# Diagonal copies moved from VectorE to ScalarE, row sums of the RMS norm moved the other way, and later token-row transposes, in a gated DeltaNet layer

### Which function is being tuned?

```python
def gdn_scan(q, k, v, g, beta, s0):
    ...
    a_mat = jnp.einsum('bchid,bchjd->bchij', kb, kc) * jnp.exp(jnp.where(strict, seg, -jnp.inf))
    sys_mat = (jnp.eye(GDN_CHUNK, dtype=jnp.float32) + a_mat.astype(jnp.float32))
    rhs = jnp.concatenate([vc * bc, kb * jnp.exp(gc)[..., None]], axis=-1).astype(jnp.float32)
    sol = lax.linalg.triangular_solve(sys_mat, rhs, left_side=True, lower=True, unit_diagonal=True).astype(q.dtype)
    ...
    def step(s, inp):
        u_c, w_c, qk_c, qd_c, kd_c, gl_c = inp
        v_new = u_c - jnp.einsum('bhid,bhde->bhie', w_c, s)
        o_c = jnp.einsum('bhid,bhde->bhie', qd_c, s) + jnp.einsum('bhij,bhje->bhie', qk_c, v_new)
        s_new = gl_c[..., None, None] * s + jnp.einsum('bhjd,bhje->bhde', kd_c, v_new)
        return s_new.astype(s.dtype), o_c
    ...

def gdn_mixer(h, s0_f, s0_b, w_in, conv_w, dt_bias, a_log, norm_w, w_out):
    proj = h @ w_in
    qkv = jax.nn.silu(dwconv1d_centred(proj[..., :GDN_QKV], conv_w))
    ...
    q = jnp.repeat(l2_normalize(q) * (GDN_HEAD_K ** -0.5), rep, axis=2)
    k = jnp.repeat(l2_normalize(k), rep, axis=2)
    g = -jnp.exp(a_log) * jax.nn.softplus(a_raw + dt_bias)
    beta = jax.nn.sigmoid(b_raw)
    o_f, s_f = gdn_scan(q, k, v, g[:, :, 0], beta[:, :, 0], s0_f)
    o_b, s_b = gdn_scan(flip_seq(q), flip_seq(k), flip_seq(v), flip_seq(g[:, :, 1]), flip_seq(beta[:, :, 1]), s0_b)
    o = rms_norm(o_f + flip_seq(o_b), norm_w) * jax.nn.silu(z)
    return o.reshape(bsz, seqlen, GDN_V) @ w_out, s_f, s_b
```

### What was edited?

The diagonal blocks of the third chunk, which VectorE copied into `Dg` (`last_diagonals`), are now copied by ScalarE (`diagonals(…, 2)`), after `negated(3)` in the head groups. For the norm, ScalarE squared each head with a sum alongside and added the epsilon; now it squares a chunk in one instruction, and VectorE sums the squares and adds the epsilon (`spread`), at three places of its order. GpSimd clears the padding of `Dg` before the third chunk's products. In the input projection the gate tiles use four PSUM banks in turn, the first of them waits for all convolutions, and the transposes of the first group's values and keys come some blocks later. The renaming of one semaphore list is left out.

```diff
--- before.py
+++ after.py
...
@@ -1544,7 +1544,7 @@
                 act.wait_ge(g_kkb, 1)
             elif i and c == LAT2:
                 if i > 1:
-                    act.wait_ge(g_sq, 3 * i - 3)
+                    act.wait_ge(g_sum, 3 * i - 3)
             elif i:
                 act.wait_ge(g_qk, 3 * i)
             act.activation(kq_of(i, c).rearrange("p k t n -> p (k t n)"), ps[:, KQ_BANK, :], ACT.Copy).then_inc(g_kqs, 1)
@@ -1555,8 +1555,6 @@
                 act.wait_ge(g_n, 1)
             elif i > 1 and c == LAT2:
                 act.wait_ge(g_yt, 3 * i - 3)
-            elif i and c == CTX:
-                act.wait_ge(g_n, 3 * i)
             act.activation(ge_of(i, c), ps[:, SEG_BANK[c], :], ACT.Exp).then_inc(g_e, 1)
 
         def diagonals(act, i, c):
@@ -1570,17 +1568,6 @@
                     N[q, :, q].rearrange("p (d m) n -> p d m n", d=2)[:, :, 4 * c:4 * c + 4, :], ACT.Copy)
             a.then_inc(g_dg, 1)
 
-        def last_diagonals(dve, i):
-            dve.wait_ge(g_n, 3 * i + 3)
-            if i:
-                dve.wait_ge(g_o5, 2 * i)
-                dve.wait_ge(g_dga, i)
-            for b in range(4):
-                q = slice(32 * b, 32 * b + 32)
-                a = dve.tensor_copy(Dg[q, :, 0:NM].rearrange("p n (d m) -> p d m n", d=2)[:, :, 8:12, :],
-                                    N[q, :, q].rearrange("p (d m) n -> p d m n", d=2)[:, :, 8:12, :])
-            chain(dve, a)
-
         def keep_values(act, i, c, bank):
             if c == CTX:
                 act.wait_ge(g_vt, 3 * i + 3)
@@ -1588,7 +1575,7 @@
 
         def keep_keys(act, i):
             act.wait_ge(g_kt, 3 * i + 3)
-            act.activation(ktok(i)[:, 0:2, :], ps[:, 3, :].rearrange("p (c n) -> p c n", c=2), ACT.Copy)
+            act.activation(ktok(i)[:, 0:2, :], ps[:, 3 if i else 7, :].rearrange("p (c n) -> p c n", c=2), ACT.Copy)
             act.activation(ktok(i)[:, 2, :], ps[:, 0 if i else 4, 0:256], ACT.Copy).then_inc(g_ktok, 1)
 
         def entry_exp(act, i, c, d, bank):
@@ -1644,12 +1631,9 @@
 
                 def squared(c):
                     act.wait_ge(g_om, 3 * i + c + 1)
-                    for h in range(4):
-                        a = act.activation(sqo[:, h * P:(h + 1) * P], ps[:, OUT_BANK[c], h * P:(h + 1) * P], ACT.Square,
-                                           scale=P ** -0.5, accum_out=ss[:, c, 0, h:h + 1])
-                    a.then_inc(g_sq, 1)
-                    act.wait_ge(g_sq, 3 * i + c + 1)
-                    act.activation(ss[:, c, 1, :], ss[:, c, 0, :], ACT.Identity, bias=eps[:, 1:2]).then_inc(g_ss, 1)
+                    if i or c:
+                        act.wait_ge(g_sum, 3 * i + c)
+                    act.activation(sqo[:, :], ps[:, OUT_BANK[c], :], ACT.Square).then_inc(g_sq, 1)
 
                 if more:
                     diagonals(act, i + 1, 1)
@@ -1659,6 +1643,8 @@
                 values(0)
                 negated(2)
                 negated(3)
+                if more:
+                    diagonals(act, i + 1, 2)
                 values(2)
                 negated(4)
                 negated(5)
@@ -1785,12 +1771,11 @@
                     weighted_products(pool, i + 1, 0)
                     weighted_products(pool, i + 1, 1)
                     decay_rows(pool, i + 1, 2)
-                    weighted_products(pool, i + 1, 2)
-                strengths(i)
-                if more:
                     pool.wait_ge(g_o5, 2 * i + 2)
                     pool.wait_ge(g_dga, i + 1)
                     pool.memset(Dg[:, :, NM:TRI], 0.0).then_inc(g_pad, 1)
+                    weighted_products(pool, i + 1, 2)
+                strengths(i)
                 if i == 0:
                     row_keys(0)
                 state_keys(i)
@@ -1834,7 +1819,7 @@
 
         def lanes(dve, i):
 
-            dve.wait_ge(g_dg, 2 * i + 2)
+            dve.wait_ge(g_dg, 3 * i + 3)
             dve.wait_ge(g_pad, i + 1)
             if i == 0:
                 dve.wait_ge(tri_ready, 1)
@@ -1913,6 +1898,12 @@
                     dve.wait_ge(g_st, 4 * i + 1 + d)
                     dve.wait_ge(g_sd, 2 * i + d + 1)
                     dve.tensor_tensor(S1[:, d, :], S1[:, d, :], ps[:, ADD_BANK[2 + d], :], ALU.add).then_inc(g_s1, 1)
+
+            def spread(i, c):
+                dve.wait_ge(g_sq, 3 * i + c + 1)
+                dve.tensor_reduce(ss[:, c, 0, :], h4(sqo[:, :]), AX_X, ALU.add).then_inc(g_sum, 1)
+                dve.wait_ge(g_sum, 3 * i + c + 1)
+                dve.tensor_scalar(ss[:, c, 1, :], ss[:, c, 0, :], 1.0 / P, RMS_EPS, ALU.mult, ALU.add).then_inc(g_ss, 1)
 
             def normed(i, c):
                 dve.wait_ge(g_rs, 3 * i + c + 1)
@@ -1942,7 +1933,6 @@
                 level_128(i)
                 if more:
                     matrices(dve, i + 1, 2)
-                    last_diagonals(dve, i + 1)
                 values(i, 1)
                 if more:
                     lanes(dve, i + 1)
@@ -1953,14 +1943,17 @@
                 new_state(i)
                 if more:
                     eliminate(dve, 8, 13)
+                spread(i, CTX)
                 values(i, 5)
                 normed(i, CTX)
                 if more:
                     eliminate(dve, 14, 19)
+                spread(i, LAT1)
                 gated_out(i, CTX)
                 if more:
                     eliminate(dve, 20, 22)
                 normed(i, LAT1)
+                spread(i, LAT2)
                 if more:
                     eliminate(dve, 23, 25)
                 gated_out(i, LAT1)
@@ -2037,7 +2030,7 @@
 
             def gate_tile(t):
                 act.wait_ge(blk_done, gin_block(t))
-                act.activation(proj[:, t, :], ps[:, t % 3, 0:TOK], ACT.Silu).then_inc(gate_done, 1)
+                act.activation(proj[:, t, :], ps[:, t % 4, 0:TOK], ACT.Silu).then_inc(gate_done, 1)
 
             def l2_square(t):
                 act.wait_ge(conv_silu, 2 + CONV_1 + t + 1)
@@ -2097,11 +2090,13 @@
                     decay_exp(act, 0, 2)
                 if s == 35:
                     diagonals(act, 0, 1)
-                if s == 40:
+                if s == 36:
+                    diagonals(act, 0, 2)
+                if s == 46:
                     keep_values(act, 0, 0, 4)
                     keep_values(act, 0, 1, 5)
-                    keep_values(act, 0, 2, 3)
-                if s == 43:
+                    keep_values(act, 0, 2, 6)
+                if s == 47:
                     keep_keys(act, 0)
                 if s == 48:
                     decay_exp(act, 1, 0)
@@ -2181,7 +2176,6 @@
                     matrices(dve, 0, 0)
             matrices(dve, 0, 1)
             matrices(dve, 0, 2)
-            last_diagonals(dve, 0)
             lanes(dve, 0)
             eliminate(dve, 1, TRI - 2)
             blocks_out(dve)
@@ -2241,11 +2235,11 @@
                 if 0 <= t < CONV_T:
                     pe.wait_ge(conv_done, DONE_1 + t + 1)
                 if t == CONV_T:
-                    pe.wait_ge(conv_done, 2 * DONE_1 - 1)
+                    pe.wait_ge(conv_done, 2 * DONE_1)
                     pe.sem_inc(gate_done, 4)
                 if t >= CONV_T:
-                    pe.wait_ge(gate_done, 20 + t - CONV_T + 2)
-                block(s, (t % 4 if t < CONV_T else t % 3) if s else 4)
+                    pe.wait_ge(gate_done, 20 + t - CONV_T + 1)
+                block(s, t % 4 if s else 4)
                 if s == 4:
                     pe.wait_ge(pick_set, 1)
                     pe.wait_ge(dt_abs, 2)
@@ -2279,26 +2273,26 @@
                     turned(pe, 0, 1)
                 if s == 34:
                     turned(pe, 0, 2)
-                if s == 38:
-                    pe.wait_ge(conv_done, 2 * DONE_1)
+                if s == 43:
                     value_rows(pe, 0, 0, 4)
                     value_rows(pe, 0, 1, 5)
-                    value_rows(pe, 0, 2, 3)
-                if s == 41:
+                if s == 45:
+                    pe.wait_ge(g_ud, 1)
+                    pe.wait_ge(g_td, 1)
+                    value_rows(pe, 0, 2, 6)
+                    key_rows(pe, 0, 0, 7, 0)
+                    key_rows(pe, 0, 1, 7, 256)
+                if s == 46:
                     pe.wait_ge(g_vtok, 3)
-                    key_rows(pe, 0, 0, 3, 0)
-                    key_rows(pe, 0, 1, 3, 256)
                     key_rows(pe, 0, 2, 4, 0)
-                if s == 46:
+                if s == 47:
+                    segments(pe, 1, 0)
+                    entry_decay(pe, 0, LAT1, 0, 6)
+                if s == 48:
                     pe.wait_ge(g_ktok, 1)
                     products(pe, 1, 0)
-                if s == 47:
-                    segments(pe, 1, 0)
-                if s == 48:
+                    entry_decay(pe, 0, LAT1, 1, 7)
                     turned(pe, 1, 0)
-                    pe.wait_ge(g_td, 1)
-                    entry_decay(pe, 0, LAT1, 0, 6)
```

(5 more changed lines are left out.)

### Where does the old version spend its time?

How to read it: one execution, slowest core, us unless ns; L and a number is a source line. 1 busy time by engine, 2 the same in 40 slices (tenths; PEclk the granted TensorE clock), 3 DMA queues, 4 the chain that set the end, 5 groups by cost and what they waited for, 6 DMA issues and landing times.

```text
span 1823.2 us, 31905 instructions
## 1 busy us (share of the span) xinstructions
PE 1638.6 (90%) x11815; PEld 1502.5 (82%) x11815; DVE 901.5 (49%) x1751; ACT 711.5 (39%) x1186; POOL 892.5 (49%) x502
## 2 busy tenths in 40 slices
PE   4999979999696999989699999989887969999895
PEld 2999976777494999989499989788777958999895
DVE  1433014555426677712652438388773247777324
ACT  2444332222533444422365554445434334444222
POOL 1555436553252555555145455676652534555451
PEclk9999988999897999989899999999888989999998
DMA  8333325777131333433232323000012322334330
GB/s 319 104 127 127 104 81 189 271 261 270 63 116 57 111 125 126 140 109 105 81 104 93 104 87 111 13 25 24 2 59 82 116 69 89 124 125 135 112 107 35
DMA packets 54959, 205.12 MB, mean 113 GB/s; under 512 B 6096, under 2 KB 6096, under 8 KB 54352
## 3 DMA queue, kind: packets, MB, share of 16 engines
q1 hardware_dynamic: 54864, 203.80, 32.9%
HBM read 196.44 MB, written 7.34 MB: 112 GB/s over the span
## 4 chain that ended last, share of the span: by engine, by line
PE 50%; issue 25%; POOL 12%; DVE 8%; DMA 3%; ACT 2%; POOLq 0%; SPq 0%; DVEq 0%; ACTq 0%; PEldq 0%
POOL wlo L289 12%; PE ps L325 7%; PE ps L326 7%; PE ps L327 7%; PE ps L2206 3%; PE ps L2208 3%; PE ps L2207 3%; DMA raw<-w_ada_in 2%; PE ps L365 2%; PE ps L931 1%; PE ps L932 1%; PE ps L1429 1%; PE ps L966 1%; PE ps L1327 1%; PE ps L954 1%
## 5 line engine op out<-in xcount | busy, mean ns | idle before, releaser
L289 POOL TENSOR_TENSOR wlo<-raw,whi 128x1024 fp32r<-128x1024 f32 (+1 forms) x201 | 510.5, 2541 | 560.3 <-ACT whi L277 560.3
L277 ACT ACTIVATE whi<-raw 128x1024 fp32r<-128x1024 f32 (+1 forms) x250 | 274.6, 1101 | 619.4 <-PE ps L327 495.6
L325 PE MATMUL ps<-hhi,whi 128*128 128x384 f32 x1096 | 373.5, 341 | 38.9 <-DVE hlo L430 34.8
L326 PE MATMUL ps<-hlo,whi 128*128 128x384 f32 x1096 | 370.3, 338 | 0.0
L327 PE MATMUL ps<-hhi,wlo 128*128 128x384 f32 x1096 | 370.0, 338 | 0.0
L325 PEld LDWEIGHTS ps<-hhi,whi 128*128 128x128 f32 x1096 | 208.2, 190 | 47.6 <-issue 31.4
L635 DVE SCALAR_TENSOR_TENSOR evac<-ps,vec,evac 128x189 f32<-128x189 f32 (+3 forms) x440 | 166.4, 412 | 99.0 <-ACT evac L589 69.4
L326 PEld LDWEIGHTS ps<-hlo,whi 128*128 128x128 f32 x1096 | 209.0, 191 | 0.0
L327 PEld LDWEIGHTS ps<-hhi,wlo 128*128 128x128 f32 x1096 | 208.7, 190 | 0.0
L571 DVE SCALAR_TENSOR_TENSOR xr<-xr,evac 128x384 f32 x32 | 73.2, 2288 | 266.7 <-ACT evac L559 266.7
L2002 POOL TENSOR_TENSOR wlo<-raw,whi 128x1024 fp32r<-128x1024 f32 x49 | 118.1, 2411 | 144.8 <-ACT whi L277 144.8
(11 more groups left out here) (285 smaller groups left out, 2904.2 us busy)
## 6 DMA issues: line engine op xcount, KB each, us to landing
raw<-w_in_in SPq DMA_DIRECT2D x98, 512.0 KB, 3.3
raw<-w_ada_in SPq DMA_DIRECT2D x96, 512.0 KB, 5.5
raw<-w_up_in SPq DMA_DIRECT2D x88, 512.0 KB, 3.3
raw<-w_down_in SPq DMA_DIRECT2D x32, 704.0 KB, 4.1
raw<-w_out_in SPq DMA_DIRECT2D x32, 512.0 KB, 3.3
s<-s_ssd_in SPq DMA_DIRECT2D x8, 256.0 KB, 6.5
o_ssd_out<-st_sb SPq DMA_DIRECT2D x8, 256.0 KB, 3.5
S<-s_gdn_in SPq DMA_DIRECT2D x4, 512.0 KB, 3.3
```

The source lines that it names most:

```text
L277: act.activation(whi[:, s.mod(SPL), 0:p.kt * P], raw[:, b.mod(RAW), 0:p.kt * P], ACT.Copy).then_inc(hi_ready, 1)
L289: pool.tensor_tensor(wlo[:, s.mod(SPL), 0:p.kt * P], raw[:, b.mod(RAW), 0:p.kt * P], whi[:, s.mod(SPL), 0:p.kt * P].bitcast(F32), ALU.subt ...
L325: pe.matmul(out, a, rhi[:, r, :], start=(r == 0), stop=False)
L326: pe.matmul(out, a, rlo[:, r, :], start=False, stop=False)
```

### How long did it take before?

| | |
|---|---|
| median of 3 runs | 1823.98 us (1820.54 to 1824.96) |
| profiled execution, its own time | 1824.96 us |
| its span in the trace | 1823.2 us |
| TensorE busy | 1638.6 us (90%) |
| VectorE busy | 901.5 us (49%) |
| ScalarE busy | 711.5 us (39%) |
| GpSimd busy | 892.5 us (49%) |
| 1100 to 1157 us (gate blocks): TensorE / VectorE / ScalarE busy | 57.0 / 34.5 / 21.2 us of 57 |
| 1225 to 1287 us (a head group): TensorE / VectorE / ScalarE busy | 55.4 / 51.4 / 29.6 us of 62 |
| mean granted TensorE clock in these two | 1.00 / 0.94 |

### What happened to the run time?

The kernel now needs 1.3% more time.

The changed kernel took 1845.38 us, median of 4 runs (1845.02 to 1849.07), against 1822.31 us for the kernel before on the same chip (4 runs). The ratio is 1.013, with a 95% interval of 1.011 to 1.015: 23 us slower. Forecast were 1830 us, with a range to 1837.

A forecast was written before the change was run, and what follows sets the result against it. It took VectorE to bound the head groups and TensorE the gate blocks. Terms: 4.5 (three groups) - 0.5 (squares) + 1.5 + 3.5 - 2 (projection) = +7 us, 1831 us; expected 1830 us, range 1821 to 1837.

The forecast's parts named there:

- the 2.62 us near the end: Second head group: VectorE's only idle time, spent waiting for TensorE's last transpose; otherwise its elimination is the longest strand.
- The moved copies: Head groups: ScalarE's copies follow its negations, so the diagonals' transpose starts 0.9 us later, about 2 in the first group.
- The sums on VectorE: Head groups: three sums over 128x512, about 0.8 us each with the small second step, 2.4 us a group.
- 2.6 us of slack: End of a head group: VectorE's idle time before the last transpose, set against the growth of the group.
- the 1.2 it carried on with: Head groups: growth of about 1.2 us per group, more in the first, 4.5 us for three groups.
- shorter squares: Last head group: ScalarE's shorter squares give back 0.5 us.
- The projection: Input projection: +1.5 us for the last convolution, +3.5 us after block 46, about 2 us given back.
- block 46: Projection: after it TensorE waits for a split, a gate tile and three copies, +3.5 us.
- the last convolution: Projection: the first gate block waits for it about 3.4 us, later waits absorb about half, +1.5 us.
- The way to end faster: Three head groups: early ScalarE copies and sums in gaps keep about 2.5 us each, 1817 us; chance of faster 0.13.
- the 4.3 us saved there: Head groups: VectorE sheds four copies of 1.08 us per group; the saving was forecast to turn into a wait.

### Why was the prediction wrong?

The direction was right and the size was not: forecast were 7 us slower, and it is 23.

**The main cause.** The moved clearing on GpSimd, together with the diagonal copies moved to ScalarE, makes some 13 of the 23 us: with both put back the kernel took 1831.84 us, 9.8 us more than the kernel before on the same chip, where the changed kernel takes 23.1 us more. The ratios are 1.0054 (1.0031 to 1.0078) and 1.0130 (1.011 to 1.015). The clearing alone, put into the kernel before, cost 7.5 us (1.0041, 1.0029 to 1.0053). It takes 0.3 us itself, but waits for ScalarE's copies into `F` and now stands ahead of the third chunk's products and of the strengths, GpSimd's scaling of `F`. Strengths end 4.7 us later in the second group, VectorE waits 2.7 us for them in each of three groups, and TensorE waits 2.79 us for VectorE in the second and third, and 0.81 us in the first.

**The step that failed: the move on GpSimd was given no term at all.** The prediction named VectorE, ScalarE and TensorE. It never asked what the clearing waits for and what now stands behind it, though the diff shows both and the trace of before shows the slot: strengths ran from 1237.27 to 1240.75 us, VectorE took them up at 1242.77, and the clearing came last. There was about 2 us of slack, and the move used 4.7. VectorE in the kernel before:

```profile
1235.67 0.68 DVE L1887 TENSOR_SCALAR W<-ps 64x512 f32<-64x512 f32 x1 [3.59 <-PE ps L1368]
1237.54 0.68 DVE L1887 TENSOR_SCALAR W<-ps 64x512 f32<-64x512 f32 x1 [1.18 <-PE ps L1368]
...
1242.77 0.67 DVE L1901 TENSOR_TENSOR F<-ps,small 64x512 f32<-64x512 f32 x1
```

The prediction also read VectorE as idle only for the 2.62 us near the end of the second group. Earlier in that group it waited 3.59 and 1.18 us for TensorE (L1368), so the first half of a group was not bound by VectorE, and a delay of TensorE there adds to the time.

**The moved copies: right mechanism, wrong start.** The times here are counted from the transpose of `Ud`, which begins a group. The prediction said that ScalarE's order sets the transpose of `Dg`, since the copies stand behind its negations, and that it comes 0.9 us late in the second group and some 2 us in the first. With GpSimd's order put back it came 0.6 us late there, 0.8 us in the third and 1.6 us in the first: the term was about right by itself. But it took the end of the negations from the kernel before, while the change shifts it. In the changed kernel they end 29.2 us after `Ud` instead of 25.2, and the transpose starts 4.85 us late: 4.0 us from the negations and the 0.9 us that was forecast. Of the 4.0 us some 2.7 are the wait for strengths. The rest comes from TensorE's lower clock behind that wait: the 32 matmuls ahead of the negations took 5.7 us (3.07 + 2.60) instead of 4.0, and ScalarE took up 0.4 of these 1.7 us.

So each of the two moves makes the other dearer. In the second group the transpose of `Dg` was 3.0 us late with the clearing moved alone, 0.6 us in the changed kernel with the clearing put back, and 4.85 us with both moved; in the third it was 0.9, 0.8 and 5.8 us. Two more kernels had both moved, those with only the sums or only the projection's part put back: 5.0 and 4.7 us in the second group, 3.6 and 5.6 us in the third. With the clearing moved alone the clock fell as well, to 0.50, but VectorE's own copies hid it. Moving work off the busy engine removed that cover. The run times are too coarse to show this: undone one at a time in the changed kernel, the two gave back 6.2 and 7.8 us, and together 13.

**The sums on VectorE: mis-sized.** The prediction gave three sums 0.8 us each and set 2.4 us against 2.6 us of slack, so nearly nothing. With GpSimd's order and the copies both put back, the sums took 4.4 us in the second group instead of 2.4, 2.0 for the three reductions and 2.4 for the small second steps, and VectorE took 2.7 us more from the transpose of `Dg` to the next `Ud` (37.0 instead of 34.3), and 1.9 in the first and third (36.7 and 34.2 instead of 34.8 and 32.4). The slack was no reserve to be spent: the last transpose, for which VectorE waits, hangs on values and outputs that VectorE itself feeds, and came later with them, so the wait only shrank from 2.62 to 1.0 us, in this kernel and in the changed one. The prediction's own terms for the second group, 0.9 + 2.4 - 2.6, also give 0.7 us and not the 1.2 it carried on with. Undone alone in the changed kernel, the sums gave back 4.5 us (1.0130 to 1.0107, intervals that overlap), but from the transpose of `Dg` to the next `Ud` a group only shrank by 0.4 to 0.6 us. Without the sums VectorE waited 1.35 us for TensorE's products in the second group, so the lateness of the first half is felt there too. The 0.5 us that shorter squares were to give back in the last group did not show: it took 52.4 us, and 52.3 before.

**The projection: about right in its sum.** The prediction had +3 us for it. TensorE waits 3.0 us for ScalarE's copies behind block 46 (forecast 3.5) and 1.8 us for the last convolution (forecast 3.4, half absorbed), and its wait for the exponential at the end shrank from 2.5 to 0.7 us. The waits of the changed kernel's TensorE, 1080 to 1165 us:

```profile
PE ps L1320 <- ACT proj L1574: 3.0, 1, 3.0
PE ps L2200 <- PEq L2239: 1.8, 1, 1.8
PE ps L1309 <- ACT ge L1558: 1.5, 2, 0.7
```

The stage took 2.0 us more in the trace. With this part put back the kernel took 1842.12 us, 18.5 us more than the kernel before on that chip instead of 23.1.

**The way to end faster** needed ScalarE's copies to end before VectorE came to its transpose. VectorE waited 4.4 to 5.2 us for them in every group, so the 4.3 us saved there were idle time throughout.

**What stays open.** One at a time, the four undoings gave back 6.2, 7.8, 4.5 and 4.6 us, which is the whole 23. With each good to some 5 us, that does not show that the parts add, and in the traces the pair does not. The sums and the projection's part are what is left with the pair put back, 9.8 us; how they share it, and how they interact with the pair, was not tried.

### What carries over to other kernels?

An engine that works in program order turns each wait into a wait of all that stands behind it. For every instruction that a diff moves, however cheap, write down what it waits for and what now stands behind it, and look up when that is needed: here 0.3 us of clearing, waiting 11 us, held back 5.5 us of work with 2 us of slack. When work moves to another engine, do not take its start from the old trace if the same diff touches what comes ahead of it. And slack in front of a wait counts only if what is waited for does not itself depend on the engine that gets the new work.

### What did the runs show of the hardware?

A 128x4 operation of VectorE took 0.17 us at its shortest and 1.21 us at its longest, over 12 of them. In the changed kernel, VectorE:

```profile
1288.10 0.68 DVE L1904 TENSOR_REDUCE ss<-sqo 128x4 f32<-128x512 f32 x1
1288.81 1.21 DVE L1906 TENSOR_SCALAR ss<-ss 128x4 f32<-128x4 f32 x1
```

and GpSimd at the same time:

```profile
1287.50 2.50 POOL L1712 TENSOR_TENSOR qkm<-qkc,masks 128x512 f32<-128x512 f32 x2
```

GpSimd's second product runs until 1290.00 us and VectorE's small operation until 1290.02. At 1276.36 us, when GpSimd was idle (from 1275.85 to 1276.61), it took 0.17 us, and so it did in all ten cases in which GpSimd stood idle. The Trainium skill's page "SBUF — State Buffer" (section "SBUF: two separate sides") says that VectorE and GpSimd share a pair of ports, and that of a VectorE operation in a two-port mode and a GpSimd operation the first to start holds it to its end while the other blocks. The two ends 0.02 us apart agree with that, though the trace does not show the mode. So the second step of a sum can cost seven times its own length. That was a small part here: 2.1 us over the 12 of them, by 4.1 us in all less 12 times 0.17.

The lower clock came behind the longer of two waits. In the changed kernel's first group TensorE waited 0.81 us ahead of its first products with `F` (L1395), and 16 of them took 2.05 us; behind 2.79 us in the second and third groups they took 3.07 and 3.78 us. First and third group:

```profile
1185.74 2.05 PE L1395 MATMUL ps<-proj,F 128*128 128x128 f32 x16 [0.81 <-DVE F L1887]
...
1323.39 3.78 PE L1395 MATMUL ps<-proj,F 128*128 128x128 f32 x16 [2.79 <-DVE F L1887]
```

A wait of under 3 us thus cost another 1.0 to 1.7 us in the 16 matmuls behind it. The wait right ahead is not all that counts: in the last group of the kernel before the same 16 took 3.52 us with none.

```profile
1366.64 3.52 PE L1395 MATMUL ps<-proj,F 128*128 128x128 f32 x16
```
